# Moving the 32-token sample from the last group of tiles to the second

## The edit

The groups keep their sizes (1, 2, 2, 2, 2), but the sample becomes tile 2, so the groups hold prompt tile 0; prompt tile 1 and the sample; prompt tiles 2, 3; 4, 5; 6, 7. Tiles are numbered in the order worked on, and `PLACE` gives a tile's place in memory. The prompt's GLA state is stored to a scratch tensor before the sample's state is loaded in group 1, and is loaded back after the sample's is stored; the first heads of group 2 wait for it. The planned steps at which the lanes of groups 1 to 4 end become 112, 264, 520, 776 where they were 112, 360, 616, 872.

```diff
+LONE = 2
 GROUPS = ((0,), (1, 2), (3, 4), (5, 6), (7, 8))
+LATE = [LONE in g for g in GROUPS].index(True)
-UNITS = [(t * P + j * T, t, j) for t in range(NT) for j in range(COPIES)] + [(SEQ, NT, 0)]
+PLACE = [NT if t == LONE else t - (t > LONE) for t in range(NT + 1)]
+UNITS = [(PLACE[t] * P + j * T, t, j) for t in range(NT + 1) for j in range(1 if t == LONE else COPIES)]
...
 def width(t):
-    return P if t < NT else DEC
+    return DEC if t == LONE else P
 def stream(t):
-    return 0 if t < NT else 1
+    return 1 if t == LONE else 0
...
 def key_tiles(t):
-    if t < NT:
-        return [(i, P) for i in range(t + 1)]
+    if t != LONE:
+        return [(i, P) for i in range(PLACE[t] + 1)]
     return [(i, P) for i in range(PAST // P)] + [(PAST // P, DEC)]
...
-    kinds = [t for t in GROUPS[g] if t == NT or t == max(i for i in GROUPS[g] if i < NT)]
+    kinds = [t for t in GROUPS[g] if t == LONE or t == max(i for i in GROUPS[g] if i != LONE)]
...
-        n = 2 * (nt - (GROUPS[g][-1] == NT))
+        n = 2 * (nt - (LONE in GROUPS[g]))
...
-            n = NB * (COPIES if t < NT else 1)
+            n = NB * (1 if t == LONE else COPIES)
...
+        def keys_stored(g):
+            return 16 * (g + 1 + (g >= LATE))
+        def units_read(t, i):
+            return sum(1 for u in range(NU) if UNITS[u][1] <= t and u % 2 == i)
...
-                    if x < 2 and t == NT:
-                        pe.wait_ge(st_in, 16 * (p + 1))
+                    if x < 2 and (t == LONE or g == LATE + 1):
+                        pe.wait_ge(st_in, 16 * (2 * p + (1 if t == LONE else 2)))
...
             def store_state(g, p):
-                if GROUPS[g][-1] != NT:
+                if g not in (LATE, NG - 1):
                     return
...
-                sp.dma_start(d["gla_prompt"][0, 0, heads].rearrange("h k v -> k h v"), state[:, heads, :]).then_inc(st_out, 16)
+                if g == NG - 1:
+                    sp.dma_start(d["gla_prompt"][0, 0, heads].rearrange("h k v -> k h v"), state[:, heads, :]).then_inc(st_out, 16)
+                    return
+                sp.dma_start(d["state"][heads].rearrange("h k v -> k h v"), state[:, heads, :]).then_inc(st_out, 16)
                 sp.wait_ge(st_out, 16 * (2 * p + 1))
                 sp.dma_start(state[:, heads, :], d["state_gla"][0, 0, heads].rearrange("h k v -> k h v")).then_inc(st_in, 16)
...
             def store_state2(g, p):
...
                 sp.wait_ge(st_out, 16 * (2 * p + 2))
+                sp.dma_start(state[:, heads, :], d["state"][heads].rearrange("h k v -> k h v")).then_inc(st_in, 16)
...
+                    if g == LATE:
+                        sp.dma_start(d["kT"][2 * i:2 * i + 2, :, SEQ:SEQ + DEC].rearrange("h p t -> p h t"),
+                                     kst[k % KBUF][:, :, n:n + DEC]).then_inc(kt_out[k % KBUF], 16)
...
-SCRATCH = {"mod": (2, 4 * D), "kT": (DH, P, TOK), "vh": (DH, P, (NT + 1) * VD), "x1": (TOK, D), "h2": (TOK, D)}
+SCRATCH = {"mod": (2, 4 * D), "kT": (DH, P, TOK), "vh": (DH, P, (NT + 1) * VD), "x1": (TOK, D), "h2": (TOK, D),
+           "state": (GH, GDK, GDV)}
```

More of the change, by code:

```diff
@@ L102, in kv_load_of @@
     per = len(kv_loads(g)) // DH
-    return x // nt * per + (1 if GROUPS[g][x % nt] == NT else 0)
+    return x // nt * per + (1 if GROUPS[g][x % nt] == LONE else 0)
 def weight_order(g):
@@ L140, in transfers @@
         return 1
-    return sum(2 if t == NT else 1 for part, h, t in kv_parts(name[0], name[2]))
+    return sum(2 if t == LONE else 1 for part, h, t in kv_parts(name[0], name[2]))
 def load_count(j):
@@ L179, in ticks @@
         out.append((("state", g, p), 0.5))
-        if GROUPS[g][-1] == NT:
+        if LONE in GROUPS[g]:
             out.extend((("gla", g, p, 1, x), 4.0) for x in range(2 + 4))
@@ L512, in gla_units @@
         def gla_units(g, last):
-            return [(ti, t, ti * P, width(t), j) for ti, t in enumerate(GROUPS[g]) if (t == NT) == bool(last) for j in range(2)]
+            return [(ti, t, ti * P, width(t), j) for ti, t in enumerate(GROUPS[g]) if (t == LONE) == bool(last) for j in range(2)]
         def gla_base(g, p, last):
@@ L535, in values_stored @@
             return (4 * (FIRST[g] + len(GROUPS[g])) + VBUF - 1 - i) // VBUF
+        def keys_stored(g):
+            return 16 * (g + 1 + (g >= LATE))
+        def units_read(t, i):
+            return sum(1 for u in range(NU) if UNITS[u][1] <= t and u % 2 == i)
         def scale_of(g):
-            return scale2 if NT in GROUPS[g] else gate1[:, 1, :]
+            return scale2 if LONE in GROUPS[g] else gate1[:, 1, :]
         def sig_of(u):
@@ L1008, in rotary @@
                             k = g * 4 + i
-                            act.wait_ge(kt_out[k % KBUF], 16 * (k // KBUF))
+                            act.wait_ge(kt_out[k % KBUF], keys_stored(g - 1))
                             if k % KBUF == KBUF - 1 and g > 0:
@@ L1074, in gla_v @@
                         for i in range(KBUF):
-                            act.wait_ge(kt_out[i], 16 * (g + 1))
+                            act.wait_ge(kt_out[i], keys_stored(g))
                     act.wait_ge(bank_made[b], before + 1)
@@ L1332, in rotary @@
                     gn = gains[:, 1 if kind == "dk" else 0, :]
-                    c4 = cos[:, t, :].unsqueeze(1).to_broadcast([P, 4, HD // 2])
-                    s2 = sin[:, t, :].unsqueeze(1).to_broadcast([P, 2, HD // 2])
+                    c4 = cos[:, PLACE[t], :].unsqueeze(1).to_broadcast([P, 4, HD // 2])
+                    s2 = sin[:, PLACE[t], :].unsqueeze(1).to_broadcast([P, 2, HD // 2])
                     gh = gn.rearrange("p (m e c) -> p m e c", m=2, e=2)
@@ L1407, in gla @@
                         for i in range(KBUF):
-                            dve.wait_ge(kt_out[i], 16 * (g + 1))
+                            dve.wait_ge(kt_out[i], keys_stored(g))
                         settle(nc.vector.memset(k_blk, 0.0))
@@ L1563, in shift @@
                     dve.wait_ge(bank_made[b], before + 1)
-                dve.wait_ge(scale_in, 16 * (g + 1 + stream(t)))
+                dve.wait_ge(scale_in, 16 * (g + 1 + (t >= LONE)))
                 settle(nc.vector.scalar_tensor_tensor(h2b[t % 2][0:n, :], x1[0:n, ti, :], mrstd[0:n, ti:ti + 1], scale_of(g)[0:n, :],
                                                       ALU.mult, ALU.mult))
-                dve.wait_ge(shift_in, 16 * (g + 1 + stream(t)))
+                dve.wait_ge(shift_in, 16 * (g + 1 + (t >= LONE)))
                 nc.vector.tensor_tensor(h2b[t % 2][0:n, :], h2b[t % 2][0:n, :], shift2[0:n, :], ALU.add).then_inc(mx_shifted, 1)
@@ L1647, in select @@
                     for u in range(2):
-                        dve.wait_ge(idx_in[u], 16 * COPIES * 2 * (t - 1))
-                        dve.wait_ge(prob_in[u], 16 * COPIES * 2 * (t - 1))
+                        dve.wait_ge(idx_in[u], 16 * COPIES * units_read(t - 2, u))
+                        dve.wait_ge(prob_in[u], 16 * COPIES * units_read(t - 2, u))
                 nc.vector.tensor_copy(idx[t % 2][:], idxf[:]).then_inc(idx_ready, 1)
@@ L1691, in finish @@
                 dve.wait_ge(rows_in[i], 16 * COPIES * (u // 2 + 1))
-                nc.vector.tensor_tensor(y[i][:], acc[i][:, 0:QC], gate2[:, 0 if u < NU - 1 else 1, :], ALU.mult).then_inc(gated2, 1)
+                nc.vector.tensor_tensor(y[i][:], acc[i][:, 0:QC], gate2[:, stream(UNITS[u][1]), :], ALU.mult).then_inc(gated2, 1)
                 dve.wait_ge(gated2, u + 1)
@@ L1736, in load_weights @@
                     for part_, h, t in kv_parts(g, name[1]):
-                        nk = (t + 1) * P
-                        if part_ == "k" and t < NT:
+                        nk = (PLACE[t] + 1) * P
+                        if part_ == "k" and t != LONE:
                             sp.dma_start(dst[:, 0:nk], d["kT"][h, :, 0:nk]).then_inc(at_, 16)
-                        elif part_ == "v" and t < NT:
+                        elif part_ == "v" and t != LONE:
                             sp.dma_start(dst[:, D:D + nk], d["vh"][h, :, 0:nk]).then_inc(at_, 16)
@@ L1755, in stored @@
                 for i in range(KBUF):
-                    sp.wait_ge(kt_out[i], 16 * (g + 1))
+                    sp.wait_ge(kt_out[i], keys_stored(g))
             def load_x(t):
@@ L1764, in load_x @@
                     sp.wait_ge(mx_shifted, FIRST[g])
-                src = d["x_prompt"][0, t * P:(t + 1) * P] if t < NT else d["x_sample"][0]
+                src = d["x_sample"][0] if t == LONE else d["x_prompt"][0, PLACE[t] * P:(PLACE[t] + 1) * P]
                 sp.dma_start(nx[0:width(t), t % 2, :], src).then_inc(x_in[t % 2], 16)
@@ L1807, in rotary @@
                     for ti, t, c0, n in places(g):
-                        dst = d["k_prompt"][0, 0, t * P:(t + 1) * P] if t < NT else d["k_sample"][0, 0]
+                        dst = d["k_sample"][0, 0] if t == LONE else d["k_prompt"][0, 0, PLACE[t] * P:(PLACE[t] + 1) * P]
```

(31 more changed lines are left out.)

## The computation

```python
h = modulate(x, norm1_gain, sh1, sc1)
z = h @ w_in                      # gq gk gv gr glr dq dk dv gates
# mixer A: gated linear attention, a recurrence over blocks of 16 tokens, state (4, 128, 256)
o_a, gla_state = gla_recurrence(q, k, v, log_a, gla_h0)     # prompt: h0 = 0, sample: state_gla
y_a = (rmsnorm(o_a, gla_gain) * silu(gr)) @ w_gla_out
# mixer B: differential attention, 8 heads, keys up to the query's own 64-token chunk (prompt),
# or the 512 cached keys and the sample's own 32
p = softmax(q1 k1) - lam * softmax(q2 k2)
y_b = (rmsnorm(p @ v, diff_gain) * (1 - lambda_init)) @ w_diff_out
x = x + gt1 * ((sigmoid(g_a) * y_a + sigmoid(g_b) * y_b) @ w_out)
# PEER: per token and head the 16 best of 128 x 128 experts, 8 heads
h2 = modulate(x, norm2_gain, sh2, sc2)
act = gelu(einsum('td,thkd->thk', h2, peer_u[idx]))
x = x + gt2 * einsum('thk,thkd->td', g * act, peer_v[idx])
```

## Baseline

| | before |
|---|---|
| median time | 4125.51 us (4124.46 to 4126.56) |
| profiled execution | 4126.67 us, span 4124.6 us |
| mean granted TensorE clock | 0.818 |
| TensorE busy | 3082.6 us (75%) |
| VectorE busy | 2706.1 us (66%) |
| ScalarE busy | 1468.7 us (36%) |
| GpSimd busy | 1247.5 us (30%) |
| moved by DMA | 1499.18 MB, mean 363 GB/s |
| gathers (rt_ring<-in_peer_uv) | 1056, 1107.36 MB, 66.9% of the DMA engines' time |

### Profiler output for the unedited kernel

How to read it: one execution, slowest core, us unless ns; L and a number is a source line. 1 busy time by engine, 2 the same in 40 slices (tenths; PEclk the granted TensorE clock), 3 DMA queues, 4 the chain that set the end, 5 groups by cost and what they waited for, 6 DMA issues and landing times.

```text
span 4124.6 us, 48841 instructions
## 1 busy us (share of the span) xinstructions
PE 3082.6 (75%) x15864; PEld 1976.9 (48%) x15864; DVE 2706.1 (66%) x7617; ACT 1468.7 (36%) x3022; POOL 1247.5 (30%) x1068
## 2 busy tenths in 40 slices
PE   7888797988788779788886798787787786633333
PEld 5577573765555347456563366544443363300000
DVE  2317458239778863588788844696787645887754
ACT  4523457113354740224555721144446501010110
POOL 0000212112233332333333323343333323455453
PEclk8888898998888889889887899887887798755555
DMA  7684886788999999999998999999999999999997
GB/s 272 225 296 157 333 306 249 264 338 320 364 370 373 383 381 391 417 406 409 401 382 343 393 393 402 417 399 395 393 376 398 403 411 416 383 414 416 403 417 328
DMA packets 269364, 1499.18 MB, mean 363 GB/s; under 512 B 44968, under 2 KB 81672, under 8 KB 97464
## 3 DMA queue, kind: packets, MB, share of 16 engines
q0 software_dynamic: 152064, 1107.36, 66.9%
q1 hardware_dynamic: 117048, 388.70, 24.9%
HBM read 1463.49 MB, written 31.36 MB: 362 GB/s over the span
## 4 chain that ended last, share of the span: by engine, by line
PE 42%; DMA 29%; DVE 15%; issue 7%; ACT 5%; SPq 2%; POOL 1%; DVEq 0%; ACTq 0%; POOLq 0%
DMA rt_ring<-in_peer_uv,rt_few_idx 21%; PE pair L643 10%; PE pair L632 8%; PE rt_acc L893 7%; PE bank L643 5%; DMA w<-in_weights 5%; DVE rt_ring L1667 4%; PE bank L632 4%; DVE rt_diag L1678 2%; PE pair L802 1%; DMA dense<-scratch_mod 1%; PE pair L737 1%; PE bank L822 1%; DVE negmax L1514 1%; DVE rt_sc L1638 1%
## 5 line engine op out<-in xcount | busy, mean ns | idle before, releaser
L1723 POOL DMA_INDIRECT rt_ring<-in_peer_uv,rt_few_idx x1056 | 1244.2, 1178 | 2847.7 <-PE rt_acc L893 2230.1
L1667 DVE SCALAR_TENSOR_TENSOR rt_ring<-rt_ring,rt_h 128x1024 f32<-128x1024 f32 x1056 | 1267.1, 1220 | 533.5 <-DMA rt_ring<-in_peer_uv,rt_few_idx 524.2
L893 PE MATMUL rt_acc<-rt_ring,rt_diag 128*32 128x512 f32 x4224 | 741.8, 777 | 581.9 <-DVE rt_diag L1678 580.0
L643 PE MATMUL pair<-dense,w 128*128 128x256 f32 (+2 forms) x3072 | 614.7, 360 | 29.4 <-DMA w<-in_weights 27.8
L643 PEld LDWEIGHTS pair<-dense,w 128*128 128x128 f32 x3072 | 530.6, 202 | 148.3 <-issue 67.3
L1222 ACT ACTIVATE rt_act_dot<-rt_dot 128x2 f32<-128x2 f32 x528 | 106.7, 202 | 1297.0 <-DVE rt_ring L1667 1267.9
L632 PE MATMUL pair<-w,dense 128*128 128x256 f32 (+1 forms) x2320 | 543.0, 391 | 7.2 <-DVE dense L1323 2.8
L893 PEld LDWEIGHTS rt_acc<-rt_ring,rt_diag 128*32 128x32 f32 x4224 | 98.9, 120 | 908.7 <-DVE rt_diag L1678 779.6
L632 PEld LDWEIGHTS pair<-w,dense 128*128 128x128 f32 (+1 forms) x2320 | 425.0, 186 | 148.9 <-issue 64.7
L1678 DVE TENSOR_SCALAR rt_diag<-cst,rt_act_dot,rt_few_prob 128x32 f32<-128x32 f32 x1056 | 265.6, 295 | 40.9 <-ACT rt_act_dot L1222 40.2
L643 PE MATMUL bank<-dense,w 128*128 128x256 f32 (+2 forms) x1408 | 274.7, 352 | 13.4 <-DMA w<-in_weights 13.0
(11 more groups left out here) (241 smaller groups left out, 3283.0 us busy)
## 6 DMA issues: line engine op xcount, KB each, us to landing
w<-in_weights SPq DMA_DIRECT2D x284, 1024.0 KB
rt_ring<-in_peer_uv,rt_few_idx POOLq DMA_INDIRECT x1056
dense<-scratch_mod SPq DMA_DIRECT2D x18, 512.0 KB, 11.5
dense<-in_x_prompt SPq DMA_DIRECT2D x16, 512.0 KB
rt_h<-scratch_h SPq DMA_DIRECT2D x33, 128.0 KB
rt_x<-scratch_x SPq DMA_DIRECT2D x132, 32.0 KB
out_k_prompt<-dense SPq DMA_DIRECT2D x32, 128.0 KB
out_v_prompt<-dense SPq DMA_DIRECT2D x32, 128.0 KB, 6.1
```

Source lines behind the costliest of these rows:

```text
L643: mm = nc.tensor.matmul(bank[b][:, 0:n], wt[:, k * CH + j * P:k * CH + (j + 1) * P], src[:, k, 0:n], start=(k == 0), stop=(k == KC - 1))
L893: mm = nc.tensor.matmul(acc[u % 2][a * T:(a + 1) * T, :], diag[b % 2][:, i, :], slot[:, D + c * BANK:D + (c + 1) * BANK], start=(q == 0), ...
L1667: dt = nc.vector.scalar_tensor_tensor(up, up, 1.0, h2[u % 2][:], ALU.mult, ALU.mult, accum_out=dot[:, b % 2, i:i + 1])
L1723: nc.gpsimd.indirect_dma_start(ring[n % RING][:], None, d["peer_uv"], bass.IndirectOffsetOnAxis(ap=few_idx[u % 2][:, c:c + 1], axis=0)).th ...
```

## Expected

Transfers were taken to set the pace from 1050 us on, TensorE only group 1's stretch and, after, group 2's. 4125 - 20 - 180 + 20 + 250 = 4195 us; expected 4190, range 4130 to 4250.

## On the chip

Run time went up by 2.1%.

The kernel after takes 4211.87 us (median, 4211.26 to 4212.48) against 4125.51 us: a ratio of 1.0209, 95% interval 1.0182 to 1.0236. It is 86 us slower. The time lies inside the stated range (4130 to 4250), 22 us above the stated 4190.

A forecast was written before the change was run, and what follows sets the result against it.

The forecast's parts named there:

- The two large terms: Group 2's (the third group's) dense stretch gives back 180 us; the gathers-only tail grows by 250 us.
- three small terms: The sum's smaller entries: group 1's stretch -20 us, group 3's no change, group 4's +20 us.
- the tail grows by 96 gathers, +250 us: Gathers-only tail after group 4's dense work: 96 more gathers at 2.6 us, with nothing running beside them, +250 us.
- the third group's stretch gives back 180 us: Group 2's dense work: 600 us of TensorE at busy share 0.86 is 695 us, against 875 before, -180.
- that this stretch is bound by TensorE: Group 2's dense work: its lane becomes TensorE-bound, 695 us against 875 before.
- The rival: Group 1 shrinks in proportion to its columns (-110 us), group 2 runs at transfer pace (about 610): about 4020 us; faster by over 2% 0.03.
- The two swaps of the state: Group 1: two state swaps through memory, set with single-buffered scores against about 50 us less TensorE work; net -20.
- The fifth and last group's dense work: Group 4, two full tiles with the longest keys: TensorE about 740 us busy against 611, +20 us.
- The fourth's, forecast unchanged: Group 3's dense stretch: no change.
- the terms of the sum (-20, -180, 0, +20, +250): Changes in us for group 1, group 2, group 3, group 4 and the tail, added to 4125 to give 4195.

## Afterwards

### Why the prediction was right

The kernel became 86 us slower (4125.51 to 4211.87), where 65 to 70 had been forecast. The two large terms held in size. The reason given for one of them was wrong, as it named one limit for a stretch that has several in turn, and three small terms missed.

**The main cause.** The sample (32 tokens) has 32 gathers of 1 MB where a full tile (128 tokens) has 128. Each group's dense work runs beside the gathers of the group before it, and what follows the last group's dense work runs beside nothing. With the sample in the second group instead of the last, 96 gathers moved from beside dense work to the tail. There they take what the transfers take, 96 in 246 us (555 to 801 us), 2.56 us each, at 401 GB/s and a DMA share of 0.98. The stretch they left, the dense work of the third group, got 173 us shorter (848 to 675), not 246, as it then ran into limits of its own: its DMA share fell from 0.96 to 0.86. With the sample one group later still, in the third, the DMA share of 0.86 moved one group later as well, the tail again took 801 us and the kernel 4233.1 us. So the tail's 246 us go with the gathers and not with the sample's own work. What comes back depends on the group: 145 us there (876 to 731) instead of 173. The Trainium skill, "DMA: Bandwidth & Descriptors", section "Where 436 GB/s comes from", puts the ceiling of one core's DMA at 435 GB/s on the SBUF side and a core's limit from memory at about 358 GB/s, a stack's 716 divided by two cores, and says that the second one binds for transfers between that memory and SBUF. Here, with one core at work, the tail moved 401 GB/s, above the second and below the first: the limit of 358 did not bind.

**Right: the tail grows by 96 gathers, +250 us.** It was +246. The plan was misread (a step is two gathers, so the tail has 304 gathers, not 280, and 208 before, not 184), but the difference does not depend on that.

**Right in size: the third group's stretch gives back 180 us.** It was 173. The forecast took the TensorE time of that dense work with its gathers (about 600 us) at a busy share of 0.86, carried over from the second group's stretch before, and the trace has 580 us busy in 675, which is 0.86. As the next paragraph shows that TensorE alone did not bind the stretch, this agreement is in part luck. The forecast also counted 0.7 us of TensorE for a gather, where its own row before has 0.62 (67.7 us for 110) and the trace after 0.61 (87.5 for 144). And it cut the stretches at other gathers, so that its 695 and 875 us were 675 and 848 in fact. The errors cancel in the difference.

**Wrong in its reason: that this stretch is bound by TensorE.** With half of each projection's contraction left out in that group, TensorE was busy 131 us less, and the stretch got only 30 us shorter (675 to 645). The stretch has parts. The first 315 us, projections and mixer A (the gated linear attention), got 14 us shorter while TensorE's busy share fell from 0.87 to 0.72, at a DMA share of 0.89. What holds them is open. In the last 225 us, merge and output and key projections, TensorE was busy 216 us, and relieved, this part went to a DMA share of 0.98 and 215 us. In the attention, 135 us, TensorE was busy 91 us and the DMA engines 0.72 of the time. Relieved of half of the projections it got 6 us shorter; with the attention itself cut to 128 keys it took 86 us instead of 117 from its first scores to its last product, and the kernel 4198.8 us. With both cuts the kernel took 4153.0 us, 59 us less than the 4211.9. In the kernel before, half of the projections were worth only 12 us (4124.7 to 4112.3), since there the transfers set the stretch. So most of the 86 us, 73 by the stretches (246 paid, 173 given back), hang on what the dense work of this one group can't hide beside 144 gathers. Whether the attention is held by VectorE (busy 107 of the 135 us) or by the chain through VectorE and ScalarE wasn't told apart.

**The rival was a third group's stretch as short as its transfers allow (about 610 us), with the second group's (group 1) shrinking in proportion to its columns, 4020 us in all.** 608 us came only in a profiled execution with both cuts, so the full kernel doesn't reach it. And the 160 columns instead of 256 made group 1's dense work only 10 us shorter (547 to 537), where 20 were forecast and the rival needed 110. TensorE was busy 41 us less, but the sample's 544 keys leave its scores with one buffer: with 512 keys that stretch took 519 us. The other 13 us or so of TensorE's saving are not accounted for, though its granted clock fell from 0.91 to 0.85. The two swaps of the state were charged in the forecast and weren't measured alone; in the trace after, TensorE waited 5.8 us for the sample's state to be loaded, and no wait of TensorE for the prompt's state to come back is in it.

**Small misses.** The fifth and last group's dense work, now with two full tiles, took 19 us more (20 forecast), with TensorE busy 736 us (740 forecast). The fourth's, forecast unchanged, took 12 us more (876 to 888), and 884 to 890 in the five kernels with the order of after. One kernel with the order of before also had 884 there, so part of it is scatter between executions; the rest stays open. Against the terms of the sum (-20, -180, 0, +20, +250) the stretches measured -10, -173, +12, +19, +246, and -8 in the start-up, which the change does not touch. That is 16 us more in all. Rounding the sum from 4195 down to 4190 added 5. So the ratio, 1.0209, came just past the 2% below which the larger chance had been put, and its interval (1.0182 to 1.0236) has both sides of it.

### What to carry to other kernels

Where a stream of transfers is laid beside compute in stages, ask for each stage which of the two has slack, and count what a change of order leaves behind the last compute. A gather taken from a stage that transfers bind gives back the time of its transfer only until another engine binds; put into the tail it costs all of that time (here it gave back 1.80 us and cost 2.56). The smallest batch of gathers belongs to the last group, where nothing hides what it starts.

A busy share over a stage is an average: 0.86 hid parts at 0.87, 0.68 and 0.96 (in order of time), and relieving the engine gave back 30 us. Before naming an engine as the limit of a stage, cut the stage into its phases and read the shares in each.

### What the runs showed of the hardware

Matmuls overlap, so their count times their mean duration is not what they cost TensorE: 528 of them with a mean of 383 ns were busy 120.0 us, not 202.

And taking work from TensorE gave back less busy time than it had cost. In the stretch of the third group's dense work in the kernel after, the projections were busy 385 us (the first, second, fourth and fifth row below). With half of each projection's contraction left out they were busy 226 us, not 192, the gathers' matmuls 95.4 us instead of 87.5, and TensorE as a whole 131 us less (580 to 449). The same cut in the kernel before took 132 us off (681 to 549). In both the mean granted clock of the stretch fell, from 0.91 to 0.80 and from 0.88 to 0.80, that is, more of it was spent at the lower of its two levels (1.2 and 2.4 GHz), and the engine now had pauses, for weights among others. The kernel after, 953 to 1628 us:

```profile
L654 PE MATMUL pair<-dense,w 128*128 128x256 f32 (+1 forms) x611 | 143.2, 393 | 0.6 <-ACT dense L1158 0.5 <-DMA w<-in_weights 0.2
L643 PE MATMUL pair<-w,dense 128*128 128x256 f32 x528 | 120.0, 383 | 0.4 <-DMA w<-in_weights 0.4
L904 PE MATMUL rt_acc<-rt_ring,rt_diag 128*32 128x512 f32 x576 | 87.5, 683 | 12.3 <-DVE rt_diag L1689 12.3
L654 PE MATMUL bank<-dense,w 128*128 128x256 f32 x288 | 65.2, 382 | 0.0
L643 PE MATMUL bank<-w,dense 128*128 128x256 f32 x240 | 56.4, 391 | 1.9 <-DMA w<-in_weights 1.1 <-DVE dense L1334 0.8
```

With the cut, 965 to 1610 us, where the lines have other numbers:

```profile
L906 PE MATMUL rt_acc<-rt_ring,rt_diag 128*32 128x512 f32 x576 | 95.4, 741 | 38.8 <-DVE rt_diag L1691 38.8
L656 PE MATMUL pair<-dense,w 128*128 128x256 f32 (+1 forms) x311 | 84.5, 424 | 22.2 <-DMA w<-in_weights 21.5 <-ACT dense L1160 0.5
L644 PE MATMUL pair<-w,dense 128*128 128x256 f32 x264 | 71.2, 425 | 6.4 <-DMA w<-in_weights 6.4
L656 PE MATMUL bank<-dense,w 128*128 128x256 f32 x144 | 35.4, 392 | 2.4 <-DMA w<-in_weights 2.4
L644 PE MATMUL bank<-w,dense 128*128 128x256 f32 x120 | 35.3, 451 | 12.9 <-DMA w<-in_weights 11.2 <-DVE dense L1336 1.7
```

Half the matmuls of the second row above (528 to 264) were busy 71.2 us, each with an 11% longer mean. In the tail, where TensorE was busy 304 of 801 us, the granted clock was 0.51. The Trainium skill, "TensorE: Matmul & The Clock Gate", section "What's actually happening", says that the throttled state is the default and that activity releases it; these rows agree.
